# A late stage in plain float32 on 32-column groups, with rows packed as quarters

## What was changed

The late stage has no splits: every step is float32. The 76 rows are padded to 96 and handled as three blocks of 32; the 512 output columns are handled as four quarters of 128, each going to its own 32 partitions of the PSUM bank, so that a step is 12 products of 32 stationary columns by 128 streamed ones. The residual stream, the squares, the scalings, and the output live in that packed form [128, 2, 384]; a matmul with `same32` sums the squares over the quarters. The turn is three 128x128 transposes; the convolution's past is added by VectorE from a parameter column, and the tail is kept and stored once. The mixers write their last 76 columns to `mixT`. Weight homes in the late stage are 28: 4 lie over the mixing stage's XL and can be filled from early on, 4 are `raw`, 6 lie over the old split buffers, 14 are `last_raw`. The host packs and unpacks rows.

```diff
-STORE_ROWS = ((0, 64), (64, KEEP))
+B32 = P // 32
+ROW_BLOCKS = -(-W // 32)
+WP = 32 * ROW_BLOCKS
+PACK = ROW_BLOCKS * P
...
-UP_PLAIN = FIRST_SLOT[G_OF[("up", FB - 1)]]
-
-
 def splits(n):
 
-    kind = OUTS[SLOTS[n][0]][0]
-    return kind in NARROW or kind in ("w_k", "w_v", "down") or kind == "up" and n % 5 in UP_SPLIT and n < UP_PLAIN
+    return OUTS[SLOTS[n][0]][0] in NARROW + ("w_k", "w_v")
...
+OVER_XL, OVER_W, LAST_RAW = 4, 2 * HL, 14
+MORE_RAW = OVER_XL + OVER_W
 BUFFER, USED_BEFORE, _last_use = {}, {}, {}
 for _n in range(len(SLOTS)):
     _r = (_n - FIRST_LATE) % (RAW + MORE_RAW + LAST_RAW)
-    BUFFER[_n] = _n % RAW if _n < FIRST_LATE else (FIRST_LATE + _r) % RAW if _r < RAW else _r
+    if _n < FIRST_LATE:
+        BUFFER[_n] = _n % RAW
+    elif _r < OVER_XL:
+        BUFFER[_n] = RAW + _r
+    elif _r < OVER_XL + RAW:
+        BUFFER[_n] = (FIRST_LATE + _r) % RAW
+    else:
+        BUFFER[_n] = _r
     USED_BEFORE[_n] = _last_use.get(BUFFER[_n])
     _last_use[BUFFER[_n]] = _n
...
-        a, b = cut(parts("up", i), 2)
-        end = max(n for n, x in enumerate(b) if x[0] == "part") + 1
-        out += a + late + b[:end] + turned("up", i)[0] + b[end:]
+        a, b = cut(parts("up", i), 3)
+        out += a + late + b + turned("up", i)[0]
         late = turned("up", i)[1]
...
-        x_tok = sb("x_tok", [W, D])
+        x_pk = sb("x_pk", [P, 2, PACK])
         raw = sb("raw", [P, RAW, KC * P])
-        WH = sb("WH", [P, HL, KC * P], F32R)
-        WL = sb("WL", [P, HL, KC * P], F32R)
...
+        same32 = sb("same32", [P, P])
...
+        mixT = SQ[:].rearrange("p a b -> p (a b)")[:, 0:KC * WP].rearrange("p (k t) -> p k t", t=WP)
...
-        more_WH = sb("more_WH", [P, MORE_HL, KC * P], F32R, into=late_ctx)
-        more_WL = sb("more_WL", [P, MORE_HL, KC * P], F32R, into=late_ctx)
         kT = sb("kT", [P, KC, N_MEM], into=late_ctx)
-        qT = sb("qT", [P, KC, W], into=late_ctx)
+        qT = sb("qT", [P, KC, WP], into=late_ctx)
         PT = sb("PT", [P, 4, W], into=late_ctx)
         prob = sb("prob", [P, HEADS, N_MEM], into=late_ctx)
         astat = sb("astat", [P, 4, HEADS], into=late_ctx)
-        FH = sb("FH", [P, NF, W], F32R, into=late_ctx)
-        FL = sb("FL", [P, NF, W], F32R, into=late_ctx)
-        xwH = sb("xwH", [P, KC, W], F32R, into=late_ctx)
-        xwL = sb("xwL", [P, KC, W], F32R, into=late_ctx)
-        xw = sb("xw", [P, KC, W], into=late_ctx)
-
-        rows_f = sb("rows_f", [P, 2, WIDE], into=late_ctx)
+        F = sb("F", [P, NF, WP], into=late_ctx)
+        xw = sb("xw", [P, KC, WP], into=late_ctx)
+
...
         def operand(kind, kk):
 
-            if kind == "w_out":
-                m, x, t = kk // 2, kk % 2, slice(WIN, P)
-                return (qT4[:, x, t], qT4[:, 2 + x, t], gateT[:, x, N - W:N], cqT[:, x, t])[m]
             if kind in LATE:
-                return (qT if kind == "w_o" else xw)[:, kk, :]
+                return {"w_out": mixT, "w_o": qT, "down": F}.get(kind, xw)[:, kk, :]
             return XO[:, kk, :]
+
+        def packed(ap):
+
+            return ap.rearrange("p (r c) -> p r c", c=P)
+
+        def by_rows(ap):
+
+            return ap[:, 0:4 * WP].rearrange("p (q t) -> p q t", t=WP)
 
...
+                elif RAW <= BUFFER[n] < RAW + OVER_XL:
+
+                    sp.wait_ge(slot_done, LAST_SLOT[G_OF[("c_i", 1)]] + 1)
+                    sp.wait_ge(*own_pool.at(0, "own"))
+                elif RAW <= BUFFER[n] < RAW + MORE_RAW:
+
+                    sp.wait_ge(slot_done, FIRST_LATE)
                 elif BUFFER[n] >= RAW:
 
-                    sp.wait_ge(slot_done, FIRST_LATE)
-                    if BUFFER[n] >= RAW + MORE_RAW:
-
-                        sp.wait_ge(*mo_act.at(0, "st"))
...
+                    sp.wait_ge(*mo_act.at(0, "st"))
...
-                elif n in NTH:
-                    o = bank(BANK[g])[0:W, :]
-                    xh, xl = (m[:, kk, :] for m in ((xwH, xwL) if kind == "up" else (FH, FL)))
-                    mm(o, xh, wh, begins, False)
-                    mm(o, xh, wl, False, False)
-                    q = mm(o, xl, wh, False, ends)
+                elif kind in LATE:
+                    x_, w = operand(kind, kk), by_k(buffer(n), kind)[:, k, :]
+                    for r in range(ROW_BLOCKS):
+                        for j in range(4):
+                            o = bank(BANK[g])[q32(j), P * r:P * r + P]
+                            q = mm(o, x_[:, q32(r)], w[:, P * j:P * j + P], begins and r == 0, ends, within=r > 0)
                 else:
...
+                if kind in LATE:
+                    rows = packed((rows_a if kind == "w_q" else rows_f)[:, i % 2, :])
+                    for r in range(ROW_BLOCKS):
+                        q = pe.transpose(by_rows(to)[:, :, q32(r)], rows[:, r, :], ident[:])
+                    q.then_inc(*turn_pe.did(g, "t"))
+                    return
...
-                    elif kind == "up":
-                        q = mm(to[:, j * P:j * P + W], rows_f[0:W + HALO, i % 2, c], turn_f[0:W + HALO, :])
...
+            def rstd(s):
+
+                if s < 3:
+                    pe.wait_ge(*xt_dve.at(s, "xw1"))
+                pe.wait_ge(*res_act.at(s, "sq1"))
+                for b in range(2):
+                    q = mm(pm[:, 1, PACK:PACK + ROW_BLOCKS], same32[:], ssq[:, s, b, :], b == 0, b == 1)
+                q.then_inc(*rstd_pe.did(s, "sum"))
...
+                    pre = by_rows(turn_bank(g))
+                    at = slice(INJ - W0 - HALO, INJ - W0)
+                    st = col("f_st", 8 * i, 8).rearrange("p (q t) -> p q t", q=4)
+                    v.tensor_tensor(pre[:, :, at], pre[:, :, at], st, ALU.add).then_inc(*post_dve.did(g, "state"))
+                    v.tensor_copy(f_tail[:, i], pre[:, :, W - HALO:W]).then_inc(*post_dve.did(g, "tail"))
...
-                    v.wait_ge(*post_act.at(g, "hi"))
-                    two = slice(2 * i, 2 * i + 2)
-                    v.tensor_tensor(FL[:, two, HALO:W], o, FH[:, two, HALO:W].bitcast(F32), ALU.subtract).then_inc(*post_dve.did(g, "lo"))
+                    v.tensor_tensor(F[:, 2 * i:2 * i + 2, HALO:W], ug[:, i % 2], uv[:, i % 2], ALU.mult).then_inc(*post_dve.did(g, "prod"))
...
-                o = x_tok[:, b * WIDE:(b + 1) * WIDE]
-                v.tensor_tensor(o, bank(BANK[g])[0:W, :], o, ALU.add).then_inc(*res_dve.did(s, f"add{b}"))
+                o = x_pk[:, b, :]
+                v.tensor_tensor(o, bank(BANK[g])[:, 0:PACK], o, ALU.add).then_inc(*res_dve.did(s, f"add{b}"))
...
-                s = {"w_q": 1, "up": 2}.get(kind)
-                if s:
+                if kind in LATE:
+                    s = 1 if kind == "w_q" else 2
                     act.wait_ge(*(rstd_act.at(1, "exp") if s == 1 else rstd_dve.at(2, "keep")))
+                    if kind == "up" and i >= 2:
+
+                        act.wait_ge(*turn_pe.at(g - 2, "t"))
+                    to, of = (packed(ap) for ap in ((rows_a if kind == "w_q" else rows_f)[:, i % 2, :], bank(BANK[g])[:, 0:PACK]))
+                    for r in range(ROW_BLOCKS):
+                        q = f(to[:, r, :], of[:, r, :], ACT.Identity, scale=rstd_col[:, s, r:r + 1])
+                    q.then_inc(*rows_act.did(g, "rows"))
+                    return
                 nt = ROWS_OF[kind]
...
-                    act.wait_ge(*late_pool.at(0, "FL"))
-                    f(FH[:, 2 * i:2 * i + 2, HALO:W], uv[:, i % 2], ACT.Copy).then_inc(*post_act.did(g, "hi"))
...
-                f(yrow[:, b * WIDE:(b + 1) * WIDE], x_tok[:, b * WIDE:(b + 1) * WIDE], ACT.Square, accum_out=ssq[0:W, s, b:b + 1])\
-                    .then_inc(*res_act.did(s, f"sq{b}"))
+                for r in range(ROW_BLOCKS):
+                    q = f(packed(yrow[:, b, :])[:, r, :], packed(x_pk[:, b, :])[:, r, :], ACT.Square, accum_out=ssq[:, s, b, r:r + 1])
+                q.then_inc(*res_act.did(s, f"sq{b}"))
...
+def _packed_rows(np, rows):
+
+    out = np.zeros((WP, rows.shape[1]), np.float32)
+    out[0:rows.shape[0]] = rows
+    return out.reshape(ROW_BLOCKS, 32, 2, B32, P).transpose(3, 1, 2, 0, 4).reshape(P, 2, PACK)
+
+
+def _unpacked_rows(np, packed):
+
+    return packed.reshape(B32, 32, 2, ROW_BLOCKS, P).transpose(3, 1, 2, 0, 4).reshape(WP, D)
...
```

More of the change, by code:

```diff
@@ L112 @@
 FIRST_LATE = FIRST_SLOT[G_OF[("w_out", 0)]]
-UP_PLAIN = FIRST_SLOT[G_OF[("up", FB - 1)]]
 def splits(n):
-    kind = OUTS[SLOTS[n][0]][0]
-    return kind in NARROW or kind in ("w_k", "w_v", "down") or kind == "up" and n % 5 in UP_SPLIT and n < UP_PLAIN
+    return OUTS[SLOTS[n][0]][0] in NARROW + ("w_k", "w_v")
 SPLIT = [n for n in range(len(SLOTS)) if splits(n)]
 NTH = {n: q for q, n in enumerate(SPLIT)}
-_down = FIRST_SLOT[G_OF[("down", 0)]]
-LOW_BY_DVE = [n for n in SPLIT if n >= _down + HL + MORE_HL - 1 and n % 3 and n - _down not in (6, 7)]
 SPLIT_BUFFER, SPLIT_BEFORE, SPLIT_AFTER, _last_use = {}, {}, {}, {}
 for _n, _q in NTH.items():
-    _late = len([m for m in SPLIT if m < FIRST_LATE])
```

(120 more changed lines are left out.)

119 lines of the change are left out of this document (49 added, 70 removed).

## What the kernel has to compute

```python
def layer(l, x, mem_k, mem_v, a_conv, a_s, b_conv, b_h, c_s, f_conv):
    mix, mix_state = mixing_block(rmsnorm(x, norm_mix[l]), ...)      # ends in concatenate([o_a, y_b, o_c]) @ w_out
    x = x + mix
    x = x + memory_cross_attention(rmsnorm(x, norm_attn[l]), mem_k, mem_v, w_q[l], w_o[l])
    f, f_conv_new = conv_ffn(rmsnorm(x, norm_ffn[l]), f_conv, w_up[l], ffn_conv_w[l], ffn_conv_b[l], w_down[l])
    return x + f, mix_state + (f_conv_new,)

def conv_ffn(h, conv_prev, w_up, conv_w, conv_b, w_down):            # D_FF = 2816, three taps
    u, conv_new = causal_dwconv(h @ w_up, conv_prev, conv_w)
    gate, val = jnp.split(u + conv_b, 2, axis=-1)
    return (jax.nn.silu(gate) * val) @ w_down, conv_new
```

## Baseline

| | us |
|---|---|
| median of 3 (457.16 to 457.89) | 457.17 |
| the profiled execution | 455.91 |
| its longest core, 4 (first to last instruction) | 454.0 |
| PE busy on that core | 407.0 (90%) |
| DVE, ACT, POOL busy | 246.5, 226.8, 216.1 |
| weights and other data moved | 81.62 MB, 180 GB/s mean |

### One profiled run, no edit

The page is one execution under the profiler, slowest core; times in us unless marked ns, Lnnn a source line. Parts: engine busy times, 40 slices in busy tenths (PEclk is TensorE's granted clock), DMA queues, the critical chain, the costliest instruction groups (busy, mean ns, idle before and its releaser), DMA issues.

```text
span 453.7 us, 7667 instructions; the slowest of 8 cores (445.4 to 454.0 us)
## 1 busy us (share of the span) xinstructions
PE 407.0 (90%) x2915; PEld 269.7 (59%) x2915; DVE 246.5 (54%) x541; ACT 226.8 (50%) x403; POOL 216.1 (48%) x187
## 2 busy tenths in 40 slices
PE   2999999998878899967999999999999999998893
PEld 2777777887655766435887783446455454545451
DVE  0487699758762457341857122113345645657873
ACT  4646677896524443647243350422465354244861
POOL 1266687943311111073469841000767686568641
PEclk9999999999965999989899999999999999998998
DMA  7984522140010113837135848999997988989700
GB/s 208 300 287 167 212 77 84 48 138 2 3 51 3 51 46 96 267 109 226 46 99 152 261 122 278 288 320 334 324 319 258 325 272 261 310 296 287 242 0 27
DMA packets 23771, 81.62 MB, mean 180 GB/s; under 512 B 3118, under 2 KB 4006, under 8 KB 23608
## 3 DMA queue, kind: packets, MB, share of 16 engines
q1 hardware_dynamic: 22722, 78.38, 54.2%
q0 software_dynamic: 800, 2.74, 1.8%
q10 hardware_dynamic: 214, 0.03, 0.0%
HBM read 78.34 MB, written 2.80 MB: 179 GB/s over the span
## 4 chain that ended last, share of the span: by engine, by line
PE 65%; DVE 15%; ACT 8%; issue 6%; DMA 3%; POOL 1%; ACTq 0%; DVEq 0%; POOLq 0%
PE pg L820 51%; PE pm L820 11%; DVE t_uv L1358 2%; DVE t_WL L1267 2%; DMA t_raw<-in_weights_dram 2%; ACT t_WH L1776 2%; DVE t_more_WL L1267 2%; DVE t_uv L1351 1%; DVE t_ug L1351 1%; DMA t_kvT<-in_x_dram 1%; ACT t_tmp L1776 1%; ACT L1776 1%; ACT t_more_WH L1776 1%; DVE t_ug L1353 1%; PE pm L1084 1%
## 5 line engine op out<-in xcount | busy, mean ns | idle before, releaser
L2186 POOL TENSOR_TENSOR t_WL<-t_raw,t_WH 128x512 fp32r<-128x512 f32 (+1 forms) x56 | 98.8, 1781 | 113.5 <-ACT t_WH L1776 113.2
L1776 ACT ACTIVATE t_WH<-t_raw 128x512 fp32r<-128x512 f32 (+2 forms) x59 | 46.2, 808 | 26.7 <-PE pg L820 17.8
L820 PE MATMUL pg<-t_XH,t_WH 128*128 128x512 f32 (+1 forms) x120 | 49.5, 413 | 1.0 <-DVE t_XL L1260 0.8
L820 PE MATMUL pg<-t_XL,t_WH 128*128 128x512 f32 (+1 forms) x120 | 46.8, 390 | 0.0
L820 PE MATMUL pg<-t_XH,t_WL 128*128 128x512 f32 x112 | 43.8, 391 | 0.0
L1776 ACT ACT_TABLE_LOAD x27 | 34.6, 1283 | 1.7 <-PEq L2442 1.3
L820 PE MATMUL pg<-t_raw,t_XO 128*80 128x512 f32 (+1 forms) x64 | 30.6, 609 | 0.0
L820 PE MATMUL pg<-t_WH,t_XH 128*128 128x512 f32 x64 | 27.8, 434 | 2.8 <-DVE t_Kn L1283 1.4
L820 PEld LDWEIGHTS pg<-t_XH,t_WH 128*128 128x128 f32 (+1 forms) x120 | 21.8, 182 | 9.1 <-DVE t_XL L1260 2.9
L820 PE MATMUL pg<-t_WL,t_XH 128*128 128x512 f32 x64 | 25.4, 397 | 0.0
L820 PE MATMUL pg<-t_WH,t_XL 128*128 128x512 f32 x64 | 25.4, 396 | 0.0
(11 more groups left out here) (370 smaller groups left out, 955.5 us busy)
## 6 DMA issues: line engine op xcount, KB each, us to landing
t_raw<-in_weights_dram SPq DMA_DIRECT2D x76, 512.0 KB, 5.3
t_more_raw<-in_weights_dram SPq DMA_DIRECT2D x30, 512.0 KB, 6.9
t_last_raw<-in_weights_dram SPq DMA_DIRECT2D x28, 512.0 KB, 7.3
t_kvT<-in_x_dram SPq DMA_DIRECT2D x4, 512.0 KB, 7.6
t_tmp<-in_mem_prompt_dram SPq DMA_DIRECT2D x1, 1024.0 KB, 12.3
t_memT<-in_mem_cols_dram SPq DMA_DIRECT2D x1, 1024.0 KB, 14.7
t_Kn<-in_cache_mem_k_dram SPq DMA_DIRECT2D x1, 1024.0 KB, 7.0
t_Vn<-in_cache_mem_v_dram SPq DMA_DIRECT2D x1, 1024.0 KB, 7.3
```

What stands on the lines that cost most here:

```text
L820: return pe.matmul(out, lhsT, rhs, start=start, stop=stop)
L1776: return act.activation(out, in_, fn, **kw)
L2186: q = pool.tensor_tensor(low_of(n)[:, m], buffer(n)[:, m], high_of(n)[:, m].bitcast(F32), ALU.subtract)
```

## Forecast, written ahead of the run

TensorE was taken to bound the late stage, with the DMA as a floor. Gains of 15 us (steps), 4 (holes), 2 (weights' start) and 2 (turns), less 1, made 22 us: 435 us, range 421 to 456 us.

## On the chip

The kernel now needs 4.3% more time.

| | before | after |
|---|---|---|
| median of 4, us | 457.53 (457.16 to 458.49) | 478.77 (474.26 to 487.0) |
| ratio, 95% interval | | 1.043 (1.034 to 1.052) |
| the profiled execution, us | 455.91 | 474.26 |
| its longest core's span, us | 454.0 | 472.2 |
| PE busy, us | 407.0 | 400.9 |

The change made the kernel slower. TensorE's busy time even fell, and the three other engines lost 33 to 85 us of work.

What follows compares the result with a forecast made beforehand.

Steps and rivals of the forecast that it cites:

- the rest of the change: Everything but shorter late steps: holes 4 us, weights' late start 2, turns 2, less 1 for the packed form; 7 us.
- The step that failed: Late stage: the earlier stage's 64 records of 32x32 products in 0.75 us show short instructions are issued fast enough.
- The length of a step: Late stage, 180 steps: 0.69 us each, 124 us instead of 139, a gain of 15 us.
- turns: Up blocks in the late stage: 1.05 us for eight records becomes six records, 2 us gained over eleven blocks.
- holes: Down product, PE 8.86 of 10 us busy: split work leaves ScalarE, GpSimd and VectorE, holes go, 4 us gained.
- the late start of the weights: Late stage: the 28 homes and the four early ones remove the weights' late start, 2 us gained.
- what the packed form adds: Late stage: three-block row scalings and the sum over partitions give back 1 us.
- The floor set by the DMA: Late stage from 273 us: 43 MB of weights, 134 us at 322 GB/s, so no end before about 415 us.
- The strongest way to the other side: Late stage: loads or feeding of 48 PE instructions aren't hidden, step 0.95 us, about 480 us; slower had chance 0.15.

## Afterwards

### Why the prediction was wrong

The forecast was 435 us, 22 us less than before; the kernel took 478.77 us, 4.3% more.

**The main cause: TensorE ran out of instructions while the weights filled the DMA.** The changed kernel issues 48 instructions for each 128x512 block of weights (a step) where a plain float32 step had 4 and a split one 6. A 16 KB piece of instructions then lasts TensorE 3.7 us, and between 272 and 430 us the engine stood still 30.1 us in all, up to 3.1 us at a time, 19 times while 25 pieces came; behind 430 us, with the DMA at 0.04 busy, 0.9 us. All 135 standstills of over 0.4 us that the eight cores had between 272 and 430 us ended 0.9 to 1.6 us after a packet of instructions had landed. With the weights' refills cut to a quarter and the same instructions, 0.2 us of standing still were left behind 315 us, where the refills set in (8.7 us stayed ahead of that), and the kernel took 440.56 us. With the traffic kept and four products of 384 columns in place of twelve of 128, it took 425.62 us, with none. Neither the traffic nor the 32-column products alone do it; many short instructions and the traffic together do.

**The second cost: the granted clock.** From 272 to 310 us it was 0.87 and from 310 to 350 us 0.90 on the slowest core, against 1.00 before: parts of the stretch ran at 1.2 GHz and not at 2.4. The engine had stood still up to 3.1 us at a time there; in the runs without standstills the clock of 310 to 390 us was 1.00. The full-speed time missing from 272 to 430 us, in stretches of 38, 40, 40 and 40 us, is 38 x 0.13 + 40 x 0.10 + 40 x 0.03 + 40 x 0.04 = 11.7 us, against 40 x 0.04 = 1.6 us before. Standstills and clock together, 30 + 10 us, are as much as the distance between the forecast gain of 22 us and the loss of 18 us in the profiled executions' spans. That they meet so closely is in part luck, for other terms of the forecast were off too: a step took 0.68 us and not 0.69, and the rest of the change gave more than was put on it, both below. Some 4 to 9 us of the loss are so left without an account.

**The step that failed** was that 64 records of 32x32 products in 0.75 us show such short instructions to be issued fast enough, so that no time was put on their supply. That burst is 128 instructions with its weight loads, half a piece, and the DMA was at 0.03 busy then. It says how fast instructions that are at hand can be issued, and nothing of how fast new ones arrive for 124 us at a stretch with the weights at 322 GB/s. In its place the runs showed 30.1 us of waiting for new pieces. The trace of before held a hint that was not looked at: from 100 to 200 us PE had two "issue" waits of 4.1 us together, one of them inside such a burst, with the DMA at 2%:

```profile
127.00 0.40 PE L820 MATMUL pg<-t_tmp 32*32 32x32 f32 x13
129.04 0.96 PE L820 MATMUL pg<-t_tmp 32*32 32x32 f32 x51 [1.64 <-issue]
```

It, too, ended 1.3 us after an instruction packet had landed, at 127.72 us. The instruction queue's 23 packets in the page were not set beside the instructions that the change adds either: 88 plain steps by 44 more and 92 split steps by 42 more are 7736, some 30 pieces more, and 53 packets came where there had been 23.

**The length of a step was right.** 0.69 us was forecast, against 0.64 if the four column groups ran side by side without any loss; 512 records in 14.55 us make 0.68 us. The four column groups overlap and their weight loads hide.

**The rest of the change was undersized.** It was put at 7 us (turns, holes, the late start of the weights, less what the packed form adds). With one product of 512 columns a step, 16 us longer over the stage than the steps of before, the kernel was level with before, 458.02 us at a ratio of 1.003, which makes the rest 15 us. With one product of 384 columns the profiled span fell from 454.0 to 420.9 us, 33 us, of which 139 - 115 = 24 us are shorter steps: 9 us are left for the rest, with the DMA near its limit. So it lies between 9 and 15 us. One term is plain: the turn of a block of up was taken to become six matmul records instead of eight, 2 us over the eleven blocks; it became three,

```profile
372.87 0.55 PE L898 MATMUL pg<-t_ident,t_rows_f 128*128 128x128 f32 x3
```

0.55 us in place of 1.05, or 5.5 us over eleven blocks.

**The floor set by the DMA held.** No end before 415 us was forecast; with one 384-column product a step TensorE's weight loads began to wait for weights, 5.3 us in the eight waits of the largest entry, and the span was 420.9 us, with 332 GB/s in its fullest stretches.

**The strongest way to the other side was the one that came.** It read "the loads or the feeding of 48 PE instructions a step aren't hidden", 480 us, and had a chance of 0.15. The total was priced right, weighed wrong, and right in part by luck: it took every step to be longer, 0.95 us, where the runs showed steps of 0.68 us, standstills between pieces and a lower clock. The rows at hand did not bear on a long stretch under load, and that alone should have widened the range beyond 456 us.

**Where a piece is held up** is shown in part. The transfer itself is hardly slower under load: the queue's lines from 272 to 430 us and from 430 to 465 us are

```profile
q8 instruction: 25, 0.41, 1.2%
...
q8 instruction: 10, 0.16, 1.9%
```

which is 1.2 us and 1.1 us a packet in the mean, 1.0 us in the median of both. From landing to going on 1.4 us pass under load, and 1.35 us at the standstill at 444.30 us with the DMA idle. What grows lies ahead of the packet: from the moment at which TensorE goes on with one piece to the start of the next packet 3.5 us pass in the median (1.4 to 6.3, 82 cases on eight cores between neighbouring standstills), against some 1.6 us at that standstill, if the piece ahead of that one lasted 3.7 us too. Added up, a new piece takes 3.5 + 1.0 + 1.4 = 5.9 us under load and 4.0 us without. That the packet waits behind the weights' packets in this time is inferred from the runs with less traffic; the place of the queueing is not shown. The Trainium skill, Runtime: NRT & Kernel Launch, section Instruction fetch mechanics, says that engines stream instructions in 16 KiB blocks of 256 through a DMA queue of their own, and that the cost of crossing a block is mostly hidden. The size of the pieces agrees with 254 instructions between standstills here; that the cost is hidden holds in these traces for pieces that last about 10 us, and nearly for those of 3.7 us while the DMA is idle, but not for 3.7 us under full traffic; there the measurement decides.

### What to carry to other kernels

Before cutting matmuls into shorter ones, count the instructions: divide the 250 or so of one 16 KB piece by those of a step, and ask how many microseconds a piece lasts and what the DMA does meanwhile. Here 3.7 us under 240 to 320 GB/s of weights was too short and about 10.5 us under 334 GB/s was long enough; what lies between wasn't measured. By the packets' times an estimate is that a piece must last about 6 us under such traffic (3.5 + 1.0 + 1.4), and 9 us at the worst (6.3 + 1.0 + 1.4). A rate read from a burst shorter than a piece, or from a stretch with an idle DMA, proves nothing for a long stretch under load.

Column groups of 32 keep their worth with long streams: four products of 384 columns a step, all else as in the changed kernel, ran at a ratio of 0.932 to before. That run uses the first block's rows alone, so it prices the form and computes something else.

### What was not expected of the hardware

- Four column groups of 32 stationary columns, 384 streamed each, took 0.66 us together, with the DMA at 334 GB/s and the clock at 1.00; twelve of 128 streamed, 0.68 us as long as instructions are at hand.
- With pieces of 10.5 us 13 packets of instructions cost nothing, with pieces of 3.7 us 25 packets cost 30.1 us: the cost does not go by the number of pieces. How it grows between the two lengths was not measured.
- TensorE went on 1.4 us in the median after an instruction packet had landed (135 cases, 0.9 to 1.6 us).
- Standstills of 1 to 3 us inside otherwise dense work went together with a granted clock down to 0.66 of full speed in one slice of 10 us, 330 to 340 us, where the kernel before had 1.00:

```profile
330.00:340.00 10.00, 7.05 (x128) 5.77 (x128) 0.56 (x1) 0.44 (x4) 0.00 (x0) 0.66 0.99 315
```
